# Adding a token's two expert rows to each other on GpSimd, for three of four chunks

**Trace summary.** The page is one execution under the profiler, slowest core; times in us unless marked ns, Lnnn a source line. Parts: engine busy times, 40 slices in busy tenths (PEclk is TensorE's granted clock), DMA queues, the critical chain, the costliest instruction groups (busy, mean ns, idle before and its releaser), DMA issues.

```text
span 1147.7 us, 13123 instructions
## 1 busy us (share of the span) xinstructions
PE 1029.5 (90%) x5160; PEld 549.3 (48%) x5160; DVE 402.8 (35%) x1115; ACT 255.2 (22%) x667; POOL 161.0 (14%) x170
## 2 busy tenths in 40 slices
PE   5999999999999999988838998989999999998890
PEld 3344644464455555444414647446455555554440
DVE  3122810362264322222234326458035432322225
ACT  3121710262121111000012226447012111110012
POOL 2000000001003333222111000000102233222210
PEclk9999999999999999999978999999999999998995
DMA  9610202215238999999978210023325999999975
GB/s 330 228 60 25 75 1 110 74 74 190 92 128 339 411 408 410 410 410 411 413 298 289 74 73 1 9 100 116 122 110 194 382 410 410 411 411 410 411 303 230
DMA packets 78814, 268.65 MB, mean 234 GB/s; under 512 B 13664, under 2 KB 17872, under 8 KB 69786
## 3 DMA queue, kind: packets, MB, share of 16 engines
q1 hardware_dynamic: 67056, 248.17, 55.3%
q0 software_dynamic: 11696, 19.62, 4.9%
HBM read 261.41 MB, written 23.10 MB: 248 GB/s over the span
## 4 chain that ended last, share of the span: by engine, by line
PE 71%; DMA 17%; DVE 5%; SPq 4%; ACT 2%; issue 1%; DVEq 0%; POOLq 0%; ACTq 0%
PE bank L735 13%; PE bank L951 12%; DMA W<-in_moe_w_up 10%; PE bank L825 10%; PE bank L747 9%; PE bank L964 7%; PE bank L766 5%; PE bank L777 2%; PE bank L940 2%; PE bank L793 2%; SPq L418 2%; DMA Q<-in_moe_w_up 2%; DMA oT<-in_moe_w_up 2%; PE bank L1071 2%; SPq L413 1%; PE bank L958 1%
## 5 line engine op out<-in xcount | busy, mean ns | idle before, releaser
L951 PE MATMUL bank<-W,K 128*64 128x256 f32 x768 | 186.1, 398 | 27.5 <-DMA W<-in_moe_w_up 25.7
L952 PE MATMUL bank<-W,K 128*64 128x256 f32 x768 | 186.2, 398 | 0.0
L951 PEld LDWEIGHTS bank<-W,K 128*64 128x64 f32 x768 | 105.6, 142 | 87.8 <-DMA W<-in_moe_w_up 29.5
L735 PE MATMUL bank<-hnT,W 128*128 128x512 f32 x336 | 145.1, 593 | 0.8 <-ACT hnT L1145 0.8
L1559 DVE SCALAR_TENSOR_TENSOR PT<-bank,V,PT 64x256 f32<-64x256 f32 x64 | 31.4, 490 | 273.8 <-ACT PT L1209 273.8
L952 PEld LDWEIGHTS bank<-W,K 128*64 128x64 f32 x768 | 105.6, 142 | 0.0
L735 PEld LDWEIGHTS bank<-hnT,W 128*128 128x128 f32 x336 | 63.5, 190 | 80.5 <-issue 79.5
L964 PE MATMUL bank<-D,PT 128*64 128x512 f32 x192 | 92.6, 604 | 0.7 <-ACT PT L1213 0.7
L966 PE MATMUL bank<-D,PT 128*64 128x512 f32 x192 | 92.6, 604 | 0.0
L587 POOL DMA_INDIRECT K<-rows,V x64 | 66.4, 1037 | 147.7 <-DVE V L1479 124.1
L1209 ACT ACTIVATE PT<-bank,V 64x256 f32<-64x256 f32 x64 | 29.9, 468 | 254.4 <-PE bank L952 251.8
(11 more groups left out here) (226 smaller groups left out, 1431.2 us busy)
## 6 DMA issues: line engine op xcount, KB each, us to landing
D<-in_moe_w_down SPq DMA_DIRECT2D x48, 1024.0 KB, 22.1
W<-in_moe_w_gate SPq DMA_DIRECT2D x48, 1024.0 KB
W<-in_moe_w_up SPq DMA_DIRECT2D x48, 1024.0 KB
hnT<-in_moe_w_down SPq DMA_DIRECT2D x16, 1024.0 KB, 21.7
W<-in_e_w_in SPq DMA_DIRECT2D x5, 2048.0 KB
Q<-in_moe_w_gate SPq DMA_DIRECT2D x8, 1024.0 KB
Q<-in_moe_w_up SPq DMA_DIRECT2D x8, 1024.0 KB
oT<-in_moe_w_gate SPq DMA_DIRECT2D x8, 1024.0 KB
```

Of the source, the lines that this page charges most:

```text
L735: last = nc.tensor.matmul(b[:, :], w[:, k, 128 * fb:128 * fb + 128], hnT[:, k, :], start=(k == 0), stop=(k == KD - 1))
L951: nc.tensor.matmul(bank[2 + e2][0:64, 0:256], xt, w[:, at:at + 256], start=first, stop=end)
L952: last = nc.tensor.matmul(bank[2 + e2][64:128, 0:256], xt, w[:, 2048 + at:2304 + at], start=first, stop=end)
```

**Old kernel.**

| what | value |
|---|---|
| time, median of 3 runs | 1150.63 us (1149.26 to 1150.66) |
| the profiled execution's own time | 1149.53 us |
| its span | 1147.7 us |
| granted TensorE clock, mean | 0.965 |
| TensorE busy | 1029.5 us (90%) |
| DVE busy | 402.8 us (35%) |
| ScalarE busy | 255.2 us (22%) |
| GpSimd busy | 161.0 us (14%) |
| chain that ended last, by engine | PE 71%, DMA 17%, DVE 5% |

**Reference program.**

```python
for layer in range(DEPTH):                       # DEPTH = 2
    hn = rmsnorm(h, attn_norm[layer])
    h = h + mixer(hn, ...)                       # even_mixer, then odd_mixer
    h = h + hierarchical_moe(rmsnorm(h, ffn_norm[layer]), ...)
return rmsnorm(h, final_norm)

# in hierarchical_moe, top-2 of the experts of one group:
act = silu(a) * u * gates[:, grp, :, None]
y = y + einsum("nef,efd->nd", act, w_down[grp])
```

**Change tried.** GpSimd adds the two halves of y_in[c] for chunks 1 to 3, in place, and DVE adds that one sum to h. Chunk 0 stays as it was. The same in both layers.

```diff
+            def sum_choices(lay):
+                for c in range(1, C):
+                    pool.wait_ge(s_yld[c], 16 * (lay + 1))
+                    nc.gpsimd.tensor_tensor(y_in[c][:, 0:DM], y_in[c][:, 0:DM], y_in[c][:, DM:2 * DM], ALU.add)\
+                        .then_inc(s_ysum, 1)
...
             expert_rows(0)
             further_tiles(0)
+            sum_choices(0)
...
             expert_rows(1)
             further_tiles(1)
+            sum_choices(1)
...
             def add_expert_rows(lay):
                 for c in range(C):
-                    dve.wait_ge(s_yld[c], 16 * (lay + 1))
-                    then(nc.vector.tensor_tensor(h[:, c, :], h[:, c, :], y_in[c][:, 0:DM], ALU.add))
                     if c == 0:
+                        dve.wait_ge(s_yld[0], 16 * (lay + 1))
+                        then(nc.vector.tensor_tensor(h[:, 0, :], h[:, 0, :], y_in[0][:, 0:DM], ALU.add))
                         dve.wait_ge(s_yhalf, 16 * (lay + 1))
-                    nc.vector.tensor_tensor(h[:, c, :], h[:, c, :], y_in[c][:, DM:2 * DM], ALU.add).then_inc(s_yadd, 1)
+                        nc.vector.tensor_tensor(h[:, 0, :], h[:, 0, :], y_in[0][:, DM:2 * DM], ALU.add)\
+                            .then_inc(s_yadd, 1)
+                    else:
+                        dve.wait_ge(s_ysum, 3 * lay + c)
+                        nc.vector.tensor_tensor(h[:, c, :], h[:, c, :], y_in[c][:, 0:DM], ALU.add).then_inc(s_yadd, 1)
                     if c:
                         norm_chunk(2 * lay + 2, c - 1)
```

More of the change, by code:

```diff
@@ L367, in trunk @@
         s_yld = [sem(f"expert_rows_loaded{c}") for c in range(C)]
+        s_ysum = sem("two_choices_summed")
         s_yadd = sem("expert_rows_added")
```

**Effect.** Run time went up by 0.62%.

| | before | after |
|---|---|---|
| median | 1150.64 us (1149.26 to 1151.4, 6 runs) | 1157.43 us (1155.58 to 1161.15, 6 runs) |
| the profiled execution's own time | 1149.53 us | 1158.96 us |
| its span | 1147.7 us | 1157.1 us |
| last norm of the second layer ends | 1144.65 us | 1154.08 us |

The kernel became slower by 6.8 us, or 0.6%: ratio 1.0062, 95% interval 1.0043 to 1.008. The profiled execution of after took 1.5 us more than the median, so its span must not be set against that of before as a whole; the stretches in which the change acts can.

The account below looks back on a forecast made before the run. DVE was taken to bound each layer's end, with GpSimd's sums and DVE's adds and norms taking turns: 3.4 us lost in the second layer, 3 in the first, 1150.6 + 6.4 = 1157.0 us, range 1150.0 to 1161.0.

Parts of the forecast that it names:

- DVE bounds the end of each layer: Second layer: DVE never waits for a load after 1131.57; first layer: TensorE's second block of transposes waits for chunk 1's norm.
- both losses pass on whole to the end: Losses of 3.4 us (second layer) and 3 us (first layer) both reach the kernel's end: 1150.6 + 6.4 = 1157.0.
- The length of a sum: GpSimd's two-input add of one chunk: 1.9 us for two reads, 2.7 with a write, 2.3 taken.
- Taking turns: GpSimd's sums and DVE's adds and norms mostly alternate at SBUF; second layer 13.4 us instead of 10.05.
- no row of the kernel before shows such a meeting: Claim that before shows no GpSimd instruction reading SBUF meeting a DVE instruction with two SBUF inputs.
- The second layer was put at 3.4 us: From 1131.57 to the last add's end: three sums (6.9), three adds (3.7), two norms (2.8), 13.4 us instead of 10.05.
- The first layer was put at 3 us: Later end of chunk 1's norm, 7.7 us after 597.85 before: 1 to 4.5 us more, 3 taken.
- The high end: First layer, to chunk 1's norm: three sums, two adds and two norms ahead, 12.2 us; 4.5 more.
- The low end: First layer, to chunk 1's norm: two sums and one add, 8.6 us; 1 more.
- The other side: Free overlap, sum about 2.3 us: last add 1.1 us earlier, first layer unchanged, 1149.5 us; chances faster 0.12, same 0.15.

**Why the kernel became slower, and what the prediction had right and wrong.**

**The main cause.** GpSimd's sums and DVE's adds and norms, which all read two operands from SBUF, don't run at the same time. Each waits until the other's instruction is over. The change takes three adds of 1.22 us per layer from DVE and puts 2.33 us of GpSimd into the same queue for each. In the second layer that is 2.33 us for the first sum, for which DVE has to wait, 1.90 us by which the norm of chunk 0 grew (3.18 instead of 1.28) and 2.13 us by which the add of chunk 2 grew (3.35 instead of 1.22). Together 6.36 us come in and 3.7 go out, 2.7 us lost; 12.68 us instead of 10.05 from chunk 1's load to the last add shows 2.6. The first layer loses 3.9 us (11.56 instead of 7.66 to the end of chunk 1's norm): all three sums come ahead of that norm (2.33, and 1.90 and 2.15 in the stretched norm and add), but only two of the three saved adds (2.45). The two stretches give 6.5 us, the medians 6.8.

That the cause is the exclusion and not the wait was shown from both sides. With the same sums made beside the old adds into a buffer nobody reads, the kernel took 1164.12 us, 13.1 more than before, and 6.05 of the second layer's 6.06 us lay in three stretched DVE instructions. With memsets in place of the sums and DVE's waits for GpSimd kept, it took 1149.27 us, 1.8 less than before, and no DVE instruction was stretched. With the change in the second layer alone it took 1153.63 us, 2.6 more.

**What bounds the stretches.** The prediction said that DVE bounds the end of each layer: an unbroken run of adds and norms in the second, and chunk 1's norm, for which TensorE's transposes wait, in the first. That held. It also said that both losses pass on whole to the end. The medians fit this, within a spread of some us between runs (the change's own ran from 1155.58 to 1161.15): the change in both layers took 3.8 us more than the change in the second alone, or 4.2 when each is set against the kernel before that was run with it, beside 3.9 in the first layer's stretch. The profiled executions alone would not have shown it (see what stays open).

**The length of a sum.** It was estimated at 2.3 us, between 1.9 and 2.7, from GpSimd's one-input copy at 0.83 ns an element; it measured 2.33 us where nothing was in its way. The Trainium skill, "GPSIMD Engine Reference", section "3.1 Elementwise — side-by-side cycle accounting", gives 4497 ns for a float32 add of 2048 elements; half of that, 2.25 us, is an estimate for 1024, and the trace is within 0.1 us of it.

**Taking turns.** The forecast hung on the step that a sum on GpSimd and an add or norm on DVE mostly take turns instead of running side by side. That held: beside the sums the norm of chunk 0 took 3.18 us and the add of chunk 2 took 3.35. The Trainium skill, "SBUF — State Buffer", section "Who interferes with whom", says that a DVE instruction with two SBUF inputs contends with a GpSimd instruction that reads SBUF, but not with one that only writes it. The trace agrees with both halves: 3.18 and 3.35 us beside sums, 1.28 and 1.22 us beside memsets.

The prediction also said that no row of the kernel before shows such a meeting. That was wrong. In the second layer's mixer a GpSimd copy, which reads one operand from SBUF, meets a small DVE add whose two operands (den and esink) both lie in SBUF:

```profile
714.52 0.16 DVE L1364 TENSOR_TENSOR den<-den,esink 128x4 f32<-128x4 f32 x1
...
722.40 1.04 POOL L685 COPY K<-oT 64x1024 f32<-64x1024 f32 x1 [18.55 <-PE bank L766]
722.71 0.74 DVE L1364 TENSOR_TENSOR den<-den,esink 128x4 f32<-128x4 f32 x1
```

Of the eight executions of this add the one beside the copy took 0.74 us, the others about 0.16, and it ended with the copy, at 723.45 against 723.44. The same 0.74 stands in the traces of all five kernels. The plain reading is that a GpSimd instruction with a single SBUF input holds such a DVE instruction up too, and this could have been read before anything was changed.

**Which terms were mis-sized.** The second layer was put at 3.4 us and lost 2.6. Each of its three sums was charged at a full 2.3 us. The first costs 2.33, but the two that collide cost 1.90 and 2.13. For the norm the missing 0.43 us can be read: the second sum ended 2.20 us after the add before it, 0.13 less than its length; the reciprocal ran beside it, 0.11 us from the add's end to the norm's start; and the norm ended 1.09 us after the sum (1144.17 to 1145.26), not 1.28. Another 0.2 us is no effect of the chip: three sums, three adds and two norms were put at 13.4 us in rounded terms and set against a measured 10.05, where the same terms for the old six adds and two norms give 10.2.

The first layer was put at 3 us, in a span of 1 to 4.5, and lost 3.9. The high end had three sums, two adds and two norms up to the end of chunk 1's norm, and this is what happened (sum, add, sum, norm, sum, add, norm), with the same shortening as above. The low end left out the third sum, and one add as well, though chunk 1's norm always stands behind the adds of chunks 1 and 2; with two adds it would have been 2.2 us. The 3 between them was a choice, not a sum. The two errors, 0.8 too much and 0.9 too little, cancelled by luck, and 1157.0 us against 1157.43 is better than its terms deserve.

**The other side.** The strongest way to no loss was free overlap, priced at 1149.5 us, 1.1 less than before. The memset kernel, which overlaps freely at nearly the same pace, took 1149.27, 1.8 less than the kernel before that was run with it, so the price was of the right size and only its condition didn't hold. It came in a different way than was thought, though: 1.7 us in the second layer and 0.4 in the first, where 1.1 and 0 had been worked out, and its stage was 0.28 us shorter than a sum.

**What stays open.** In the profiled executions the first instruction behind chunk 1's load in the first layer starts at 597.85 us before and at 599.67 (the change), 598.31 (sums into scratch), 599.69 (memsets) and 600.56 (second layer alone), ahead of anything that was changed. From TensorE's third block of transposes to the same point of the second layer, where nothing was changed either, they take 515.60 us before and 517.55, 518.52, 517.23 and 516.04. Neither spread is explained. And of the first layer's 3.9 us 3.0 were left by TensorE's third block of transposes in these two executions (18.12 us from chunk 1's load before, 21.16 after). So the 9.4 us between the spans of before and after can't be fully shared out among causes.

**What to carry to other kernels.**

Before moving an elementwise instruction from DVE to GpSimd, look at what DVE does meanwhile. If its instructions read two operands from SBUF, the work isn't moved beside them but put between them, at GpSimd's length: here 2.33 us in the place of 1.22. Work for GpSimd that only writes SBUF overlapped in these runs. In a trace the sign is an instruction whose length jumps (1.28 to 3.18 us) with no idle time ahead of it: the wait is counted as busy, and DVE's busy total hides the saved work. Look for this sign in the kernel before as well: one odd length among equal instructions (0.74 us among 0.16) can show the collision before anything is built.

**What the runs showed of the hardware beyond that.**

- The turns alternated. With both engines holding ready work, neither ran two of these instructions in a row: the third sum was ready at the end of the second, and yet the waiting norm went first (1.12 us of it inside the sum's 3.31 us). In each case the one that went first had also started first: the norm at 1142.08, the third sum at 1144.14, the add of chunk 2 at 1145.18. The same alternation appears in both layers of the change and of the kernel with scratch sums.
- The exclusion hits GpSimd too: a sum measured 2.33 us alone and 3.14 to 3.37 us behind a DVE instruction.
- TensorE gave some time back in the first layer. From the second block of transposes to the third it took 10.39 us before (605.58 to 615.97) and 9.54 after (611.29 to 620.83). In both the granted clock stood at 0.50 of full speed (the lower of its two levels, 1.2 of 2.4 GHz) through the first two blocks and part of the matmuls behind them, and then rose to 1.00; its mean over the stretch was 0.74 before and 0.81 after. The change isn't shown to be the reason: with the second layer alone changed, the same stretch took 9.94 us at 0.78.
